# A hybrid decoder layer on eight cores: order of the front's loads and projections, filler of the chunk steps, and order of the later stages

### What is the reference?

```python
h = RMSNorm(x)                         # D_MODEL 1024, prompt 2048 rows a core
q, k, v, og, ig, fg, gb, gc, u = split(h @ w_in)   # 4 heads of 128; conv groups 512 wide
# matrix memory, chunkwise, per head; C, n, m carried from chunk to chunk
b = cumsum(log_sigmoid(fg)); m_t = max(b + m, max(dlog))
scores = (q @ k.T) * exp(dlog - m_t)
num = scores @ v + exp(b + m - m_t) * (q @ C)
hm = num / max(|den|, exp(-m_t)); C = cdec * C + (w * k).T @ v
hm = rmsnorm_per_head(hm) * sigmoid(og)
yc = gb * causal_conv3(gc * u)
x += concat(hm, yc) @ w_out
x += relu(RMSNorm(x) @ w_up)**2 @ w_down            # D_FF 4096
x += sigmoid(RMSNorm(x) @ w_ple_gate) * (p @ w_ple_proj)
y = RMSNorm(x)
# the sample rows take the same layer, one step each, with a state of their own
```

### Which lines change?

The queries of the first two blocks run plane by plane with four banks open, each plane as soon as it is scaled; the first three blocks' square sums go in halves; key weights are loaded in two halves, and the activations do not wait for the value weights. Keys are evicted by ScalarE instead of VectorE. Of the values, chunks 0 to 2, of the keys, blocks 0 and 1, and one convolution group stay in the front; the other keys and values join the list of dense groups in the chunk loop, in which output gates and convolution groups now alternate. Weight slots and load points follow that order. Small sample steps move by one chunk; one reduction of the sample state moves later in the output projection; the last down product of the sample block is issued after the first row product; the last row of the end is finished in halves.

```diff
-    names = [('og', h, tb) for tb in range(NB) for h in range(4)]
-    names += [('cv', c, tb, jj) for c in range(4) for tb in range(NB) for jj in (1, 2, 0)]
+    names = values(16) + heads('k', 4) + heads('og', 0) + conv(0, 1) + values(3) + heads('k', 2, (0, 1)) + conv(0, 2) + values(4) + heads('k', 2, (2, 3))
+    names += conv(0, 3) + values(5) + heads('k', 3) + conv(0, 4) + values(6) + heads('og', 1) + conv(1, 0) + values(7) + conv(1, 1) + values(8) + heads('og', 2, (0,))
+    names += conv(1, 2) + values(9) + heads('og', 2, (1,)) + conv(1, 3) + values(10) + heads('og', 2, (2,)) + conv(1, 4) + values(11) + heads('og', 2, (3,)) + conv(2, 0)
+    names += values(12, 13) + conv(2, 1) + values(14, 15) + conv(2, 2) + heads('og', 3, (0,)) + conv(2, 3) + heads('og', 3, (1, 2)) + conv(2, 4) + heads('og', 3, (3,))
+    names += heads('og', 4) + conv(3, 0) + conv(3, 1) + conv(3, 2) + conv(3, 3) + conv(3, 4)
+    total = sum(width_of(name) for name in names)
     edges = []
     for i in range(NT):
         for share in (0.3, 0.65, 1.0):
-            edges.append((i + share) * TC)
+            edges.append((i + share) * total / NT)
     slots = [[] for e in edges]
...
+            def q_by_rows(tb):
+                bs = [bank('front', ACT, 'q', tb, h) for h in range(4)]
+                for kc in range(8):
+                    pe.wait_ge(*DVE.at('h', 0, tb, kc))
+                    for h in range(4):
+                        if kc == 0 and h % 2 == 0:
+                            pe.wait_ge(*k['wq%d' % (h // 2)].at('w'))
+                        inst = pe.matmul(Pf(bs[h])[:, 0:WIDTH[tb]], wq[:, h, kc, :], hT[:, kc, cols(tb)], start=(kc == 0), stop=(kc == 7))
+                        if kc == 7:
+                            inst.then_inc(*PE.up('q', tb, h))
+
+            def dense_group(name, ring):
+                n = width_of(name)
+                if name[0] == 'k':
+                    _, tb, h = name
+                    b = bank(ring, ACT, *name)
+                    pe.wait_ge(*k['wk%d' % (h // 2)].at('w'))
+                    pe.wait_ge(*DVE.at('h', 0, tb, 7))
+                    group(Pf(b)[:, 0:n], [(wk[:, h, kc, :], hT[:, kc, cols(tb)]) for kc in range(8)], *name)
+                    return
+                if name[0] == 'v':
+                    c = name[1]
...
             pe.wait_ge(*POOL.at('ident'))
             banks.take('gates', DVE, 'g1')
             ones0(0)
+            q_by_rows(0)
             gates(0)
-            q_proj(0)
-            k_proj(0)
             ones0(1)
+            q_by_rows(1)
+            front(heads('k', 0))
             gates(1)
-            q_proj(1)
+            front(heads('k', 1, (0,)))
             ones0(2)
-            k_proj(1)
+            front(heads('k', 1, (1, 2, 3)))
+            q_proj(2, [0])
+            ones0(3)
+            q_proj(2, [1])
+            ones0(4)
+            q_proj(2, [2, 3])
             gates(2)
-            q_proj(2)
-            v_proj(0)
-            ones0(3)
-            v_proj(1)
-            ones0(4)
             gates(3)
             gates(4)
-            q_proj(3)
...
             pe.transpose(out=Pf(b)[0:64, 128:256], in_=gtm[:, 64:128], identity=identf).then_inc(*PE.up('gt'))
-            q_proj(4)
-            k_proj(2)
...
             pe.transpose(out=Pf(b)[0:1, 64:128], in_=R['bn'][:, 127:128], identity=identf[0:64, 0:64]).then_inc(*PE.up('gl'))
...
             b = bank('front', ACT, 'gc')
             pe.wait_ge(*DVE.at('wlr'))
...
-            k_proj(4)
-            v_proj(2)
+            q_proj(3, [2, 3])
...
             inst.then_inc(*PE.up('gq'))
-            v_proj(3)
-            v_proj(4)
...
+            q_proj(4)
+            front(FRONT_CONV)
...
-            down_last([6, 7])
             for s in range(NR + 2):
                 if s < NR:
                     down_rows([6, 7], s)
+                    if s == 0:
+                        down_last([6, 7])
...
                 if s == NR:
                     turned(2, s - 1)
-                if s == 1:
+                if s == 2:
                     ones4(2)
-                if s == 4:
-                    gate_last()
...
+            def dense_out(name):
+                n = width_of(name)
+                if name[0] == 'cv' and name[3] != 1:
+                    return
+                act.wait_ge(*PE.at(*name))
+                b = banks.of(*name)
+                if name[0] == 'k':
+                    _, tb, h = name
+                    n = min(n, SEQ - START[tb])
+                    act.activation(out=kb(tb)[:, h, 0:n], in_=Pf(b)[:, 0:n], func=AF.Copy).then_inc(*ACT.up('out', *name))
+                    if tb == 4:
+                        act.activation(out=ks[:, h, :], in_=Pf(b)[:, n:n + NS], func=AF.Copy).then_inc(*ACT.up('out', *name))
...
+            gate(512, 'gr', 14, 0)
+            gate(512, 'gr', 14, 1)
+            for half in range(2):
+                act.wait_ge(*DVE.at('xr', 3, 14, half))
+                act.wait_ge(*ACT.now())
+                act.activation(out=sqr[:, 0:512], in_=xr(14)[:, half * 512:half * 512 + 512], func=AF.Square,
+                               accum_out=ssr[:, 2, 14 + half:15 + half]).then_inc(*ACT.up('sr', 3, 14, half))
...
@@ -957,34 +1029,29 @@
             def sums0(tb):
                 n = WIDTH[tb]
-                dve.wait_ge(*ACT.at('sq0', tb))
-                step(dve.tensor_tensor(out=sq0[:, 0:4, 0:n], in0=sq0[:, 0:4, 0:n], in1=sq0[:, 4:8, 0:n], op=ALU.add))
-                step(dve.tensor_tensor(out=sq0[:, 0:2, 0:n], in0=sq0[:, 0:2, 0:n], in1=sq0[:, 2:4, 0:n], op=ALU.add))
-                if tb >= 2:
-                    dve.wait_ge(*PE.at('ones', 0, tb - 2))
-                dve.tensor_tensor(out=nacc0[tb % 2][:, 0:n], in0=sq0[:, 0, 0:n], in1=sq0[:, 1, 0:n], op=ALU.add).then_inc(*DVE.up('ss', 0, tb))
-
-            def k_out(tb):
-                n = min(WIDTH[tb], SEQ - START[tb])
-                for h in range(4):
-                    dve.wait_ge(*PE.at('k', tb, h))
-                    b = banks.of('k', tb, h)
-                    dve.tensor_copy(out=kb(tb)[:, h, 0:n], in_=Pf(b)[:, 0:n]).then_inc(*DVE.up('out', 'k', tb, h))
-                    if tb == 4:
-                        dve.tensor_copy(out=ks[:, h, :], in_=Pf(b)[:, n:n + NS]).then_inc(*DVE.up('out', 'k', tb, h))
-
+                for half in range(2):
+                    o = half * 4
+                    dve.wait_ge(*ACT.at('sq0', tb, half))
+                    step(dve.tensor_tensor(out=sq0[:, o:o + 2, 0:n], in0=sq0[:, o:o + 2, 0:n], in1=sq0[:, o + 2:o + 4, 0:n], op=ALU.add))
+                    if tb < 3:
...
+            sums0(0)
             dve.wait_ge(*k['cst'].at('cst'))
-            sums0(0)
             normed(0, 0, range(8), rst0[0])
             sums0(1)
-            k_out(0)
             normed(0, 1, range(8), rst0[1])
             sums0(2)
             normed(0, 2, range(8), rst0[0])
-            k_out(1)
             sums0(3)
+            sums0(4)
             normed(0, 3, range(8), rst0[1])
-            sums0(4)
             normed(0, 4, range(8), rst0[0])
             dve.wait_ge(*PE.at('g1'))
...
                 if t >= 1:
                     normed_rows(1, t - 1)
+                if t in (7, 10, 13):
+                    reduced((t - 7) // 3)
             normed_rows(1, 14)
+            reduced(3)
             relu2(0, 0)
             reduced(4)
...
             for fo in range(8):
                 resid(1, ('op', 4, fo), 4, fo)
             relu2(1, 2)
+            normed(1, 4, range(8), rst)
             downs(0, 2)
-            normed(1, 4, range(8), rst)
             relu2(0, 4)
...
             pool.wait_ge(*k['xa0'].at('x'))
-            pool.dma_start(out=wq[:, 0:2].rearrange("p h k n -> p (h k n)"), in_=w_in[:, 0:2048]).then_inc(*k['wq0'].up('w'))
-            pool.dma_start(out=wq[:, 2:4].rearrange("p h k n -> p (h k n)"), in_=w_in[:, 2048:4096]).then_inc(*k['wq1'].up('w'))
+            for half in range(2):
+                pool.dma_start(out=wq[:, half * 2:half * 2 + 2].rearrange("p h k n -> p (h k n)"), in_=w_in[:, half * 2048:half * 2048 + 2048]).then_inc(*k['wq%d' % half].up('w'))
             pool.wait_ge(*k['xa1'].at('x'))
-            pool.dma_start(out=wk.rearrange("p h k n -> p (h k n)"), in_=w_in[:, 4096:8192]).then_inc(*k['wk'].up('w'))
+            for half in range(2):
+                pool.dma_start(out=wk[:, half * 2:half * 2 + 2].rearrange("p h k n -> p (h k n)"), in_=w_in[:, 4096 + half * 2048:6144 + half * 2048]).then_inc(*k['wk%d' % half].up('w'))
             pool.wait_ge(*k['cst'].at('cst'))
             pool.tensor_scalar(out=mhh, in0=mhcol, scalar1=0.5, scalar2=None, op0=ALU.mult).then_inc(*POOL.up('mhh'))
-            pool.wait_ge(*k['xa2'].at('x'))
+            pool.wait_ge(*k['xb3'].at('x'))
             pool.dma_start(out=wv.rearrange("p k n -> p (k n)"), in_=w_in[:, 8192:12288]).then_inc(*k['wv'].up('w'))
+            load_conv(0)
             for tb in range(NB):
```

(139 more changed lines are left out.)

246 lines of the change are left out of this document (131 added, 115 removed).

### Where does the old version spend its time?

One profiled execution on the slowest core, in us unless ns is written; L12 is line 12 of the kernel. 1 busy time (PEld: TensorE's weight loads), 2 busy tenths in 40 slices (PEclk: granted clock), 3 DMA queues, 4 the chain that ended last, 5 costly groups with the idle time before them and its releaser, 6 DMA issues.

```text
span 936.2 us, 16116 instructions; the slowest of 8 cores (930.0 to 936.2 us)
## 1 busy us (share of the span) xinstructions
PE 836.7 (89%) x5012; PEld 439.9 (47%) x5081; DVE 571.6 (61%) x979; ACT 332.3 (35%) x767; POOL 220.2 (24%) x267
## 2 busy tenths in 40 slices
PE   0697998888898869999899999999999998999994
PEld 0343544454554434455454545445454464454442
DVE  3564233588888667765556657556665645656764
ACT  2433235653454445532121221121121132447453
POOL 1000025743553122111020200202000002365564
PEclk9998999999999989999999999999999999899998
DMA  7750245237176921131251340615119051011212
GB/s 197 186 155 13 34 83 90 78 105 170 47 170 171 163 76 46 52 84 46 46 91 46 67 114 16 121 46 113 45 41 163 1 91 45 23 47 59 81 68 91
DMA packets 18867, 79.15 MB, mean 85 GB/s; under 512 B 2770, under 2 KB 3538, under 8 KB 14562
## 3 DMA queue, kind: packets, MB, share of 16 engines
q0 software_dynamic: 4464, 29.91, 18.6%
q1 hardware_dynamic: 14322, 48.21, 17.2%
HBM read 94.97 MB, written 13.08 MB: 115 GB/s over the span
## 4 chain that ended last, share of the span: by engine, by line
PE 70%; DVE 12%; issue 5%; DMA 5%; ACT 5%; POOL 2%; DVEq 1%; ACTq 0%; POOLq 0%; SPq 0%
PE psum L343 67%; DVE arena L954 2%; DMA arena<-w_in 2%; DMA arena<-sC 2%; DMA arena<-xT 1%; DVE arena L1151 1%; PE psum L544 1%; ACT arena L849 1%; ACT arena L789 1%; DVE psum L1047 1%; DVE arena L1048 1%; DVE psum L1044 1%; POOL arena L1459 1%; DVE arena L1075 0%; DVE arena L1043 0%
## 5 line engine op out<-in xcount | busy, mean ns | idle before, releaser
L343 PE MATMUL psum<-arena 128*128 128x512 bf16 (+6 forms) x4359 | 803.0, 341 | 49.0 <-DVE arena L954 19.1
L343 PEld LDWEIGHTS psum<-arena 128*128 128x128 bf16 (+1 forms) x4428 | 398.6, 99 | 420.7 <-issue 67.2
L874 ACT ACTIVATE arena<-psum 128x512 f32<-128x512 f32 (+2 forms) x160 | 81.8, 514 | 297.2 <-PE psum L343 283.1
L1139 DVE TENSOR_TENSOR arena<-arena,psum 128x512 f32<-128x512 f32 x240 | 160.3, 685 | 38.5 <-PE psum L343 38.2
L1176 DVE TENSOR_TENSOR arena<-arena,psum 128x512 bf16<-128x512 f32 (+2 forms) x160 | 92.3, 584 | 132.6 <-ACT arena L874 130.8
L1389 POOL DMA_DIRECT2D arena<-w_down x8 | 4.4, 546 | 281.5 <-DVE arena L1131 152.9
L849 ACT ACTIVATE arena<-arena 128x1024 bf16<-128x1024 f32 x45 | 47.3, 1051 | 49.5 <-POOL arena L1459 39.9
L1459 POOL TENSOR_TENSOR arena<-arena 128x512 f32<-128x512 f32 (+1 forms) x38 | 48.0, 1284 | 12.3 <-DVE arena L1248 11.7
L1151 DVE SCALAR_TENSOR_TENSOR arena<-arena 128x1024 bf16<-128x1024 f32 x30 | 44.7, 1489 | 8.6 <-PE psum L343 3.4
L954 DVE SCALAR_TENSOR_TENSOR arena<-arena 128x512 bf16<-128x512 f32 (+3 forms) x64 | 31.9, 570 | 23.1 <-ACT arena L672 23.1
L860 ACT ACTIVATE arena<-psum 128x1024 bf16<-128x1024 bf16 x30 | 30.3, 1015 | 41.6 <-PE psum L544 41.6
(11 more groups left out here) (191 smaller groups left out, 566.9 us busy)
## 6 DMA issues: line engine op xcount, KB each, us to landing
arena<-w_up POOLq DMA_DIRECT2D x8, 1024.0 KB, 13.1
arena<-w_down POOLq DMA_DIRECT2D x8, 1024.0 KB, 10.9
arena<-sC SPq DMA_DIRECT2D x16, 512.0 KB, 3.8
yT<-arena SPq DMA_DIRECT2D x15, 512.0 KB, 2.6
arena<-xT SPq DMA_DIRECT2D x6, 1024.0 KB, 7.7
arena<-xR SPq DMA_DIRECT2D x3, 2048.0 KB, 13.0
arena<-gscr SPq DMA_DIRECT2D x16, 256.0 KB, 4.4
sCo<-arena SPq DMA_DIRECT2D x8, 512.0 KB, 2.7
```

Source lines behind the costliest of these rows:

```text
L343: inst = pe.matmul(out, l, r, start=(i == 0), stop=(i == len(pairs) - 1))
L874: act.activation(out=rtmp[i % 2][:, 0:n], in_=Pf(banks.of('up', fb, fc, tb))[:, 0:n], func=AF.Relu).then_inc(*ACT.up('relu', i))
L1139: dve.tensor_tensor(out=xr(t)[:, hs], in0=xr(t)[:, hs], in1=Pf(banks.of(*key, t, half)), op=ALU.add).then_inc(*DVE.up('out', *key, t, half))
```

### What were the times without the change?

| | |
|---|---|
| time, median of 3 runs | 940.09 us (938.52 to 987.87) |
| the profiled execution | 937.79 us; span of its slowest core 936.2 us |
| TensorE busy | 836.7 us, 89% of the span |
| VectorE busy | 571.6 us, 61% |
| ScalarE, GpSimd busy | 332.3 us, 35%; 220.2 us, 24% |
| granted TensorE clock, mean by core | 0.975 to 0.98 |
| chain that ended last | PE 70%, DVE 12%, issue 5%, DMA 5%, ACT 5% |

### What was expected?

The prediction took TensorE, busy 89% of the span, as the bound, so only gaps and lost clock could shrink. Its terms, 11 + 10 + 3 + 3 + 2 = 29 us, less about 3 for new waits, gave 914 us, range 900 to 932.

### Faster or slower?

The edit saved 3.2% of the run time.

| | before | after |
|---|---|---|
| median of 4 runs | 939.31 us (935.56 to 987.87) | 908.69 us (905.89 to 1051.58) |
| ratio after to before | | 0.9677, 95% interval 0.9616 to 0.9738 |
| TensorE busy, us (slowest core: 4, then 7) | 836.7 | 839.8 |
| TensorE idle, us (span less busy, same cores) | 99.5 | 64.5 |
| granted clock, mean by core | 0.975 to 0.98 | 0.977 to 0.981 |

The page of the kernel after begins like this; the slices of the third and fourth lines are 22.6 us each.

What follows compares the result with a forecast made beforehand.

Steps and rivals of the forecast that it cites:

- Front: 20 to 150 us: feeding first queries plane by plane and earlier query work close 8 us of gap and 3 of clock.
- The clock term: Front, 20 to 150 us: of about 6.5 us lost at a granted clock of 0.95, 3 us come back.
- Chunk loop: 150 to 330 us: more projection groups and spread convolutions lower VectorE's load to about two thirds; 10 us of a 26.9 us gap.
- Front and loop together: From 20 to 330 us: the 11 us of the front and the 10 us of the chunk loop.
- Transition: 330 to 350 us: later sample reductions free about 3 us of a 7.1 us gap caused by the row norms.
- Last stages: Last-stage start, its first product moved later: 3 us of a 5.5 us gap; end, last row halved: 2 us.
- The end: End of the kernel, 11.7 us of gap: the halved last row gives 2 us.
- New waits on the gate chain: The gate chain has less work to hide behind; about 3 us are taken off the gain.
- The way to the other side: Moved groups lengthen the loop, new weight loads arrive late, the front gives back less: about 948 us; slower by over 2%: 0.04.

### Why was the prediction right, and which terms were not?

The prediction was 914 us in a range of 900 to 932; measured were 908.69 us, 0.9677 of the kernel before. Its frame held: TensorE's gaps were to close and its work to stay. On the slowest cores the gaps fell from 99.5 to 64.5 us, and on core 7 its busy time stayed (839.97 and 839.84 us). **The main cause of the gain is that TensorE waits less for VectorE: its gaps fell by 14.6 us in the front and the chunk loop together and by 14.1 us behind them, and two edits carry most of the time, the later place of four reductions of the sample state (11.6 us) and the first queries plane by plane (about 7 us).** With the edits from the output projection on alone, the kernel took 921.69 us (ratio 0.9833, 15.7 of some 30 us). Of these, 11.6 us lie in the stretch where only one edit acts, the later place of the sample state's reductions. With the whole change but the first two blocks' queries by heads and not plane by plane, it took 914.67 us: the ratio is 0.9762 against 0.9677, which is 8.0 us, 6.9 us of it in the front. But that the sum came out so near is partly luck, as two of its terms missed in opposite directions: front and loop were put at 21 us, 18 with the new waits taken off, and gave 11.3, and all behind them at 8 us and gave 18.1.

- **Front, 11 us by the prediction (8 of gap, 3 of clock).** By medians over the cores TensorE's gap in the front fell from 34.8 to 29.0 us, 5.8 us. The mechanism was right: with the queries by heads again the front takes 108.0 in place of 101.1 us, and the waits for the norms of the first two blocks are 5.86 and 7.14 us in place of 2.27 and 2.61 us. All waits of the front's products on the normalising multiply were 15.9 us before, 8.3 us after and 16.4 us with the queries by heads. The clock term failed. On core 7 the mean granted clock of the front fell from 0.95 to 0.92, which is 137.3 x 0.05 = 6.9 us of lost clock before and 101.9 x 0.08 = 8.2 us after. In 30 to 40 us it was busy 6.00 us at a granted clock of 0.51, about the lower of its two levels, 1.2 GHz, around waits of 1.10 and 2.53 us for square sums and of 2.61 us for the first plane. Feeding it by planes is not the reason: by heads the same 10 us have 0.60, the next 0.72, and the front 0.90. And the square sums in halves, which the prediction did not price, double the products with ones of three blocks: those took 5.2 us before and 9.8 us after on the slowest cores, about the 4.3 us by which TensorE's busy time of front and loop rose on core 7 (247.3 to 251.6 us). They also bring something that no run shows by itself: with the queries by heads the first products behind the first norm start at 19.96 us, before the change at 23.14 us (core 7).
- **Chunk loop, 10 us.** Its gap fell by 8.8 us (24.6 to 15.8), and VectorE's share of it from 126.97 of 172.0 to 125.17 of 195.0 us on the slowest cores, 74% to 64%, as forecast. But it had read the wrong wait. It named the largest single one, of the transposes on the gated output; these transposes waited 11.5 us before and still 9.0 us after (medians over the cores, with all that ended their waits). The wait that went is one that it did not list: the products of the state update waited 9.0 us before, for VectorE's convolution work and for ScalarE, and not at all after. Filler covers part of both: with keys and values back in the front the transposes waited 12.7 us and the state update 2.2 us. This kernel took 909.53 us, ratio 0.9707 against 0.9677, and 5 us more up to the sample product by medians over the cores. With all output gates ahead of the convolutions it took 909.74 us, the loop 2.8 us longer; with the keys evicted by VectorE 912.09 us, 1.9 us of it in the front. In both the state update waits for nothing. Each of these is small and within or at the edge of the noise of the whole; no single edit brings the old wait back, so which of them took the rest of it off stays open.
- **Front and loop together, 21 us by the prediction, came to 11.3 us** (305.8 to 294.5). Gaps gave 14.6 us, and some 3 us of busy time came back, the products with ones above all.
- **Transition, 3 us.** This term was the most mis-sized, against 11.6 us for the later reductions alone: the stretch from the first output row to the sample product fell from 101.8 to 90.6 us. The prediction read a gap of 7.1 us and took less than half of it. VectorE's own timeline would have shown what the gap was made of: 5.70 us on core 7 in which it stood at the first reduction for GpSimd's product, 1.87 us for the reduction, and a row norm of 2.55 us in place of 1.28. The change calls the first four reductions three rows later each. The first then comes without a wait and behind the norm, and the smaller gaps behind it and the clock of 0.97 (1.00 after) go too. That VectorE does nothing else while it stands agrees with the Trainium skill, PSUM — Partial Sum Buffer, section Engine vs sequencer instructions, by which the queues of ScalarE, VectorE and GpSimd are strict FIFO.
- **Last stages, 5 us.** 6.9 us were measured from the sample product to the end. The prediction named a gap of 5.5 us at the start of the last stage, and put 3 us on it; in its place stand two waits, of 1.38 and 1.55 us, so 2.5 us of it were gained. Other waits of this stage grew, one pair from 1.70 to 2.49 us and the last from 0.54 to 1.62 us. A wait of 3.2 us for the sample block's norm, in the feed-forward blocks, is gone since the norm is issued before a down product; the prediction had not listed it. The end, from TensorE's last product to the last instruction, took 936.2 - 925.0 = 11.2 us before and 904.3 - 894.4 = 9.9 us after: 1.3 us of the 2 us forecast.
- **New waits on the gate chain, 3 us taken off.** The first scores now wait 1.8 us, and the second 1.2 us where they waited 1.0 us before: 2.0 us more, near in size. But on six of eight cores the profile puts the 1.8 us down to VectorE's last step on the convolution group that now stands in the front, and not to the gate chain.
- **The way to the other side**, that the moved groups add their whole time to the loop while its chain stays, did not come: the loop grew by 24.1 us and the front shrank by 35.4 us.

With the whole change but the early reductions, the output rows took 96.2 us, and with the old front and loop 101.8 us. The stall itself differs by core (none on core 7 at 93.7 us, 3.6 us on core 3 at 99.9 us), with the moment at which the sample state lands. With the old front and loop GpSimd begins its first product 21.8 us after the first addition of an output row, with the new ones 18.4 us (medians), and the median stall is 5.1 against 0.9 us. Why the load of the state lands sooner there was not tried. The time of that kernel stands on one run (913.47 us), so it is less certain than the others. Also not tried alone are the square sums in halves, the order of the weight loads and the edits of the last stage.

### What carries over to other kernels?

When a stretch of the bounding engine shows a gap, read the timeline of the engine that it waits for before sizing it: an instruction there that waits for a third engine, ahead of work that is urgent, costs its wait, its own length and what stands behind it, and moving it a few steps later can be worth more than the gap that one saw: 11.6 us here, for one of 7.1 us. At the start, let products begin with the first piece that is ready, above all in a block whose end releases the preparation of the next. Filler in a loop can be worth less than the waits that it hides: here 3 to 5 us, and most of a wait of 9.0 us was gone without it. And sum a product's waits over all that ended them, on the same core or over all: one line of core 7 shows a fall to 1.8 us where the product waits 8.3 us.

### What did the runs show of the hardware that was not expected?

- A row norm on VectorE (128x1024, two inputs of SBUF) takes 1.28 us, but 2.55 us right behind the stalled reduction on core 7, and 2.80 and 2.50 us on core 4, where GpSimd ran its own products of 128x1024 at 335.0 to 336.9 and 338.6 to 340.5 us, across those two norms (335.2 to 338.0 and 339.1 to 341.6 us). It can fall on the other side: on core 6 the same norm, at 330.56 us, took 1.28 us, and GpSimd's product, begun at 330.64 us, took 2.96 us in place of 1.90. The Trainium skill, GPSIMD Engine Reference, section Specifications, says that GpSimd shares its SBUF interfaces with VectorE, with contention for VectorE instructions with two SBUF inputs. The trace agrees. So the stall also pushed norms into GpSimd's busy time.
- TensorE, fed a plane at a time, did 32 products of 128x384 in 8.23 us and 32 of 128x512 in 9.27 us, while packed groups of 16 of 128x512 take 3.62 us, 7.2 us for 32. The granted clock was 1.00 in the first of the two (17.8 to 26.1 us) and 0.76 in the second (36.0 to 45.3 us). Slower work that starts early still won 6.9 us of the front.
